# Other places for the modulation blocks and small tables of a conditioned trunk kernel, and the value norm's weight as a column

## The edit

- The eight later `w_ada` blocks stand at other places in the order of loads: behind SC_X, SC_B, GATE_A, U, GATE_B of the first half and SC_C, SC_B, GATE_A of the second (before: behind SC_C, SC_X, SC_B, GATE_A of each half).
- They are weighed in the sections SC_C, SC_B, GATE_A, U, GATE_B of the first half and SC_C, SC_B, GATE_A of the second (before: the first ahead of the sections, then in SC_C, SC_X, SC_B, GATE_B of the first half and SC_C, SC_X, SC_B of the second). The sums over partitions follow U of the first half and GATE_A of the second.
- `w_spatial`, the spatial bias, the rest of `b_ada` and the router's tables are asked for behind later sections.
- `ln_v_g` is no longer broadcast to 128 partitions and multiplied into `HV`. It comes as a column per channel group, and multiplies the spatial product where the spatial bias is added.

```diff
     SPLITS = 2
+    LOADED_AFTER = [(0, SC_X), (0, SC_B), (0, GATE_A), (0, U_), (0, GATE_B), (1, SC_C), (1, SC_B), (1, GATE_A)]
+    WEIGHED_IN = [(0, SC_C), (0, SC_B), (0, GATE_A), (0, U_), (0, GATE_B), (1, SC_C), (1, SC_B), (1, GATE_A)]
+    ADA_LOADED = {at: (1 + n // 4, n % 4) for n, at in enumerate(LOADED_AFTER)}
+    ADA_WEIGHED = {at: (1 + n // 4, n % 4) for n, at in enumerate(WEIGHED_IN)}
+    ADA_SUMMED = {(0, U_): 1, (1, GATE_A): 2}
+    BIAS_ADDED = {(0, GATE_B): 1, (1, U_): 2}
     units = [("ada", 0, q) for q in range(4)] + [("in", V_, h) for h in range(NH)]
...
             units.append(("in", s, h))
-            if i < 4:
-                units.append(("ada", 1 + h, i))
+            if (h, s) in ADA_LOADED:
+                units.append(("ada",) + ADA_LOADED[h, s])
     units += [("out", 0, h) for h in range(NH)]
...
         wsT = tmp[:, 4 * D:5 * D].rearrange("p (g t) -> p g t", g=NG)
-        lng = tmp[:, 5 * D:6 * D]
         late = tmp[:, 6 * D:8 * D]
...
         scm = late[:, 7 * P + 2 * E + 2 * KT:7 * P + 2 * E + 3 * KT]
+        lng = late[:, 7 * P + 2 * E + 3 * KT:7 * P + 2 * E + 4 * KT]
         sig = late[:, 8 * P:8 * P + HALF]
...
         hf = tmp[:, D:3 * D].rearrange("p (k t) -> p k t", t=T)
-        rows = EW[0:7 * KT, HALF:HALF + P]
+        rows = EW[0:8 * KT, HALF:HALF + P]
         row_sum = stat[:, 58:59]
...
         s_x = sem("s_x"); s_rows = sem("s_rows"); s_bada_rest = sem("s_bada_rest"); s_first = [sem(f"s_first{c}") for c in range(PARTS)]; s_ada_top = sem("s_ada_top"); s_aside = [sem(f"s_aside{r}") for r in range(2)]; s_gffn = sem("s_gffn")
-        s_ws = sem("s_ws"); s_bs = sem("s_bs"); s_lng = sem("s_lng"); s_rw = sem("s_rw")
+        s_ws = sem("s_ws"); s_bs = sem("s_bs"); s_rw = sem("s_rw")
         s_bgu = sem("s_bgu"); s_bdn = sem("s_bdn"); s_gfin = sem("s_gfin"); s_out = sem("s_out")
...
                     sp.dma_start(dst, src).then_inc(landed(n)[0], 16)
-                if n == split_units[3]:
+                if n == split_units[4]:
                     sp.wait_ge(modT_done, 4)
                     sp.dma_start(ws_nat, w_spatial[0].rearrange("g t s -> t g s")).then_inc(s_ws, 16)
-                    sp.dma_start(lng, ln_v_g[0].partition_broadcast(P)).then_inc(s_lng, 16)
+                if n == split_units[6]:
                     sp.dma_start(bs_all, b_spatial[0].partition_broadcast(P)).then_inc(s_bs, 16)
-                if n == split_units[3]:
                     for j in range(4):
                         sp.dma_start(mod[32 * j:32 * j + 32, 1:3, :], ba[j][1:3].partition_broadcast(32)).then_inc(s_bada_rest, 16)
-                if n == split_units[5]:
+                if n == split_units[10]:
                     gf = norm_ffn_g[0].rearrange("(j n) -> j n", j=NH)
...
             act.dma_start(rows[5 * KT:7 * KT, :], b_ada[0][0:2 * D].rearrange("(k p) -> k p", p=P)).then_inc(s_rows, 16)
+            act.dma_start(rows[7 * KT:8 * KT, :], ln_v_g[0].rearrange("(k p) -> k p", p=P)).then_inc(s_rows, 16)
             act.wait_ge(cols_ready, 1)
...
             V.tensor_copy(cols[:, :], B[6][:, 0:7 * KT]).then_inc(cols_ready, 1)
+            step(V.tensor_copy(lng, B[6][:, 7 * KT:8 * KT]))
             dve.wait_ge(cols_ready, 1)
...
             split_low(2)
-            weigh(1, 0)
             split_low(3)
...
             step(V.reciprocal(stat[:, VRST:VRST + TA], stat[:, VSTD:VSTD + TA]))
-            dve.wait_ge(s_lng, 16)
-            for a in range(TA):
-                step(V.tensor_scalar(HV[:, a, :], HV[:, a, :], stat[:, NMU + a:NMU + a + 1],
-                                     stat[:, VRST + a:VRST + a + 1], ALU.add, ALU.mult))
-                V.tensor_tensor(HV[:, a, :], HV[:, a, :], lng, ALU.mult).then_inc(v_ready, 1)
+            for a in range(TA):
+                V.tensor_scalar(HV[:, a, :], HV[:, a, :], stat[:, NMU + a:NMU + a + 1],
+                                stat[:, VRST + a:VRST + a + 1], ALU.add, ALU.mult).then_inc(v_ready, 1)
 
...
 
-            dve.wait_ge(s_bs, 16)
             for h in range(NH):
...
                             c = 2 * h + b
+                            dve.wait_ge(s_bs, 16)
                             dve.wait_ge(sp_done, c + 1)
-                            bias = bs_all[:, 4 * h + 2 * b:4 * h + 2 * b + 2, :].unsqueeze(2).broadcast_to([P, 2, TA, P])
-                            V.tensor_tensor(stmp.rearrange("p (t a n) -> p t a n", t=2, a=TA),
-                                            B[6][:, :].rearrange("p (t a n) -> p t a n", t=2, a=TA), bias, ALU.add).then_inc(sp_used, 1)
-                            dve.wait_ge(sp_used, c + 1)
+                            for t in range(2):
+                                g = 4 * h + 2 * b + t
+                                ts = slice(T * t, T * t + T)
+                                V.scalar_tensor_tensor(stmp[:, ts].rearrange("p (a n) -> p a n", a=TA), B[6][:, ts].rearrange("p (a n) -> p a n", a=TA),
+                                                       lng[:, g:g + 1], bs_all[:, g, :].unsqueeze(1).broadcast_to([P, TA, P]),
+                                                       ALU.mult, ALU.add).then_inc(sp_used, 1)
+                            dve.wait_ge(sp_used, 2 * c + 2)
                             dve.wait_ge(sec_act, act_bank(h, s, b))
...
                             V.tensor_tensor(accB[:, two, :], accB[:, two, :], accC[:, two, :], ALU.add).then_inc(m_sum, 1)
-                        if b == 0 and n < 3:
-                            weigh(1 + h, n + 1)
-                        if b == 0 and s == GATE_B and h + 1 < NH:
-                            weigh(2 + h, 0)
-                    if s == U_:
-                        add_bias(1 + h)
+                        if b == 0 and (h, s) in ADA_WEIGHED:
+                            weigh(*ADA_WEIGHED[h, s])
+                    if (h, s) in BIAS_ADDED:
+                        add_bias(BIAS_ADDED[h, s])
                 m_low(h, 1)
...
             keep_warm(WARM_FIRST, B[5])
-            pe.wait_ge(s_rows, 64)
-            TR(B[6][:, 0:7 * KT], rows, ident[0:7 * KT, 0:7 * KT]).then_inc(rowsT_done, 1)
+            pe.wait_ge(s_rows, 80)
+            TR(B[6][:, 0:8 * KT], rows, ident[0:8 * KT, 0:8 * KT]).then_inc(rowsT_done, 1)
 
...
                 else:
-                    pe.wait_ge(sp_used, c)
+                    pe.wait_ge(sp_used, 2 * c)
                 for g in (2 * c, 2 * c + 1):
...
                         spatial(2 * h + 1)
-                    if s == GATE_A:
-                        sum_weighed(1 + h)
+                    if (h, s) in ADA_SUMMED:
+                        sum_weighed(ADA_SUMMED[h, s])
 
...
                         pe.wait_ge(sec_act, act_bank(NH - 1, GATE_B, 1))
-                        pe.wait_ge(sp_used, NG // 2)
+                        pe.wait_ge(sp_used, NG)
                         for q in range(QW):
```

## What the kernel has to compute

```python
# one layer, 256 tokens, width 1024, 32 experts, float32
mod = silu(c) @ w_ada + b_ada          # -> sh_m, sc_m, g_m, sh_f, sc_f, g_f
h   = rms_norm(x, g) * (1 + sc_m) + sh_m
z   = h @ w_in                         # sections sc_x | sc_B | sc_C | u | v | gate_A | gate_B
yA  = sc_B * causal_dwconv3(sc_C * sc_x)
v   = layer_norm(gelu(v)) * ln_v_g     # no bias
s   = tril(w_spatial) @ v + b_spatial  # per group of 128 channels, per chunk of 128 tokens
yB  = gelu(u) * s
x   = x + g_m * ((sigmoid(gate_A) * yA + sigmoid(gate_B) * yB) @ w_out)
h   = rms_norm(x, g_ffn) * (1 + sc_f) + sh_f
x   = x + g_f * moe(h)                 # top 4 of 32 experts, clamped SwiGLU
out = rms_norm(x, g_final)
```

## The kernel as it stood

| what | before |
|---|---|
| time of the profiled execution | 1153.63 us |
| its span | 1151.8 us |
| TensorE busy, share of the span | 957.4 us, 83% |
| VectorE busy | 357.2 us, 31% |
| ScalarE busy | 243.4 us, 21% |
| moved from and to memory | 467.30 MB, mean 406 GB/s |
| TensorE waiting for `wl` (L743) in 40 to 280 us | 4.2 us in two waits, the longest 3.8 us |
| window 76 to 80 us: TensorE busy, granted clock | 0.47 of 4 us, 0.81 |
| windows 80 to 84 and 84 to 88 us: granted clock | 0.50, 0.84 |
| one piece of `wh` by ScalarE (L556), mean | 1719 ns |

### Its profile

One profiled execution on the slowest core, in us unless ns is written; L12 is line 12 of the kernel. 1 busy time (PEld: TensorE's weight loads), 2 busy tenths in 40 slices (PEclk: granted clock), 3 DMA queues, 4 the chain that ended last, 5 costly groups with the idle time before them and its releaser, 6 DMA issues.

```text
span 1151.8 us, 23787 instructions
## 1 busy us (share of the span) xinstructions
PE 957.4 (83%) x9707; PEld 505.7 (44%) x9708; DVE 357.2 (31%) x801; ACT 243.4 (21%) x365; POOL 8.6 (1%) x28
## 2 busy tenths in 40 slices
PE   7989999998986976987888888888876876876784
PEld 5789999743442321433333333443321322331331
DVE  3689796571221111212121121221211211211112
ACT  3435444530110110111111111110100100100112
POOL 0010000000000000000000000000000000000000
PEclk9989999999998998999998999999998998898997
DMA  9999788999999999999999999999999999999996
GB/s 358 377 340 357 293 311 318 412 400 428 427 425 427 426 426 427 426 426 425 425 426 427 427 426 426 427 426 427 426 426 426 427 426 427 427 426 426 427 424 273
DMA packets 62413, 467.30 MB, mean 406 GB/s; under 512 B 5180, under 2 KB 6516, under 8 KB 27572
## 3 DMA queue, kind: packets, MB, share of 16 engines
q1 hardware_dynamic: 62144, 466.65, 98.1%
q10 hardware_dynamic: 244, 0.29, 0.1%
HBM read 465.87 MB, written 1.05 MB: 405 GB/s over the span
## 4 chain that ended last, share of the span: by engine, by line
PE 42%; DMA 40%; SPq 8%; DVE 6%; issue 4%; ACT 1%; PEldq 0%; DVEq 0%; ACTq 0%
PE B L1405 22%; DMA trio<-in_w_down_dram 21%; DMA W<-in_w_down_dram 14%; PE B L1093 10%; SPq L411 4%; PE B L1424 3%; DMA W<-in_w_gate_up_dram 3%; SPq L413 3%; PE B L1414 2%; DVE wl L743 2%; DMA spare<-in_w_ada_dram 2%; PE B L1351 2%; PE B L1357 1%; DMA raw<-in_w_in_dram 1%; DVE spare L793 1%
## 5 line engine op out<-in xcount | busy, mean ns | idle before, releaser
L1405 PE MATMUL B<-W,trio 128*32 128x512 f32 (+1 forms) x4784 | 451.4, 522 | 85.6 <-DMA W<-in_w_gate_up_dram 77.3
L1405 PEld LDWEIGHTS B<-W,trio 128*32 128x32 f32 x4784 | 163.3, 112 | 347.7 <-issue 168.2
L661 ACT ACTIVATE EW<-EW 128x256 f32<-128x256 f32 x46 | 19.2, 416 | 683.1 <-DVE EW L1023 683.1
L1023 DVE TENSOR_SCALAR EW<-B 128x256 f32<-128x256 f32 x46 | 19.5, 425 | 463.9 <-PE B L1405 463.9
L1093 PE MATMUL B<-hh,wh 128*128 128x256 f32 x384 | 110.4, 288 | 4.2 <-DVE wl L743 4.2
L1093 PE MATMUL B<-hl,wh 128*128 128x256 f32 x384 | 109.8, 286 | 0.0
L1093 PE MATMUL B<-hh,wl 128*128 128x256 f32 x384 | 109.7, 286 | 0.0
L1414 PE MATMUL B<-b_gu,trio 128*32 128x512 f32 x368 | 50.4, 616 | 66.6 <-issue 55.2
L743 DVE TENSOR_TENSOR wl<-raw,wh 128x2048 fp32r<-128x2048 f32 (+1 forms) x36 | 73.3, 2074 | 18.2 <-ACT wh L556 17.7
L556 ACT ACTIVATE wh<-raw 128x2048 fp32r<-128x2048 f32 (+1 forms) x36 | 60.2, 1719 | 84.0 <-DMA raw<-in_w_in_dram 53.8
L1093 PEld LDWEIGHTS B<-hh,wh 128*128 128x128 f32 x384 | 74.9, 195 | 4.6 <-issue 4.0
(11 more groups left out here) (245 smaller groups left out, 689.8 us busy)
## 6 DMA issues: line engine op xcount, KB each, us to landing
W<-in_w_gate_up_dram SPq DMA_DIRECT2D x112, 2048.0 KB, 35.2
W<-in_w_down_dram SPq DMA_DIRECT2D x48, 2048.0 KB, 38.4
spare<-in_w_gate_up_dram SPq DMA_DIRECT2D x16, 2048.0 KB, 28.6
trio<-in_w_down_dram SPq DMA_DIRECT2D x15, 2048.0 KB, 41.0
raw<-in_w_in_dram SPq DMA_DIRECT2D x12, 2048.0 KB, 9.5
raw<-in_w_ada_dram SPq DMA_DIRECT2D x9, 2048.0 KB, 9.6
raw<-in_w_in_dram SPq DMA_DIRECT2D x4, 1024.0 KB, 15.7
raw<-in_w_out_dram SPq DMA_DIRECT2D x2, 2048.0 KB, 8.9
```

What stands on the lines that cost most here:

```text
L661: A(sg, gs, ACT.Sigmoid, scale=ALPHA).then_inc(sig_ready, 1)
L1023: V.tensor_scalar(halves(gs), paired(GU[:, 0:QC]), LIMIT, None, ALU.min).then_inc(gmin_ready, 1)
L1405: t = M(o, src[:, k % KQ, CAP * (k // KQ):CAP * (k // KQ) + CAP], w, start=(first and k == 0), stop=(k == KT - 1))
```

## Expected

The prediction took the mixer as bound by TensorE from about 109 us on, with a later mixer ending the kernel later by about as much: 1154 + 42 - 3 = 1193 us, range 1174 to 1205 us.

## Measured

The kernel now needs 4.7% more time.

| what | before | after |
|---|---|---|
| time, median | 1154.3 us (4 runs) | 1208.45 us (4 runs, 1206.95 to 1209.1) |
| ratio after to before, 95% interval | | 1.0468, 1.045 to 1.0486 |
| span of the profiled execution | 1151.8 us | 1206.9 us |
| moved from and to memory | 467.30 MB | 466.78 MB |
| last sum over partitions on TensorE starts | 178.00 us | 229.61 us |

The change costs 54 us. Nearly all of it arises before the experts: the last row is 54.4 us later, and the end of the span 55.1 us.

What follows compares the result with a forecast made beforehand.

Steps and rivals of the forecast that it cites:

- Direction and mechanism: Mixer sections: VectorE weighs, waits for request and landing, then ScalarE piece, splits, products; about 21 us against TensorE's 11.5.
- The start: Start of the mixer: the second `w_ada` block was estimated to be weighed by 94 us.
- The early stall before 80 us: Before 80 us: SC_B arrives sooner, so the 3.8 us stall and the slow clock after it go.
- the six later ones follow at about 21 us each: Mixer, after the second block: six `w_ada` blocks are weighed about 21 us apart, the last ready near 220 us.
- 3 us off: Whole kernel: 3 us deducted for 0.5 MB no longer moved and for transfers that use the pauses.
- the 42 us of delay: Last sum over partitions on TensorE, before at 178.0 us: it waits for the last weighed block, 42 us later.
- The prediction's case for the other side, 1147 us: Landings hidden after all; only the early stall of 4.2 us and some 3 us of slow clock vanish, giving 1147 us.

## Afterwards

### Why the prediction missed its range

The main cause of the outcome: the weights of the sections (`w_in`) and the modulation blocks (`w_ada`) share a ring of three 2 MB places, and in the changed kernel VectorE no longer uses the blocks in the order in which they are asked for. At five sections the place for the next weights is freed by a weighing that stands in the same section as the split of these weights, so VectorE, which runs both in program order, waits 9.9 to 10.3 us each time for the landing and the high part. At a sixth it waits 8.3 us, because the request itself came late. With the blocks weighed about one section earlier, in the order of their loads, and all else as changed but the place of the first sum, the kernel took 1158.7 us instead of 1208.45 us. With only the weighing moved later in the kernel before, and its first sum with it, it took 1187.84 us instead of 1154.79 us.

- **Direction and mechanism: held at five of the six places.** The prediction said that weighing, request, landing, high part, split and the section's products would follow each other in about 21 us, where TensorE needs 11.5 us a section. The weighings of the changed kernel start 20.55, 21.28, 21.97 and 21.71 us apart in the first four stretches, with idle gaps of 9.85 to 10.30 us, and the sixth stretch is 20.64 us.
- **The start: held.** The second block was to be weighed by 94 us; its weighing ends at 93.6 us. The early stall before 80 us is gone, as forecast: TensorE is busy for all of the 60 to 80 us window, at a granted clock of 1.00.
- **The failed step: "the six later ones follow at about 21 us each", so that the last is ready near 220 us.** The fifth of the six stretches took 29.72 us, and the last weighing ended at 229.45 us; this stretch makes 8.7 of the 9.4 us between. The prediction looked at the place that each split needs, and not at the request in front of it: the weights of the second GATE_A had a free place from 171 us on, but SyncE issues in program order and stood at a `w_ada` block that waited for a weighing until 179 us. Then both blocks had to travel, and the landing took 13.78 us instead of 7.85 to 8.24 us. With the last two `w_ada` blocks asked for one section later this stretch was 23.4 us. So 6.3 us of it were the late request; without it the stretch, which holds the work of two sections, still took 2.4 us more than the 21 us. That kernel took 1195.45 us, but the same edit also took away the 10 us wait at the second U, so its 13 us are not the price of the late request alone. The Trainium skill, page "DMA: Bandwidth & Descriptors", section "Anatomy of one DMA — SWDGE (gpsimd) path", says that DMA engines do not wait on semaphores and that any such wait is done by the sequencer that issues. The trace agrees for SyncE: the two requests left at 179.08 and 179.51 us, right behind the weighing.
- **A term left out: the slow clock after the wait.** TensorE stood still for 18.6 us ahead of the last sum. The granted clock of the windows 218 to 224 and 229 to 235 us was 0.50, that is 1.2 GHz, and in 235 to 242 us 0.95. The sum, the spatial product and the product of U took 1.93, 2.01 and 12.49 us, against 0.99, 1.09 and 11.51 us before, at full clock: 2.8 us more.
- **A term that did not come: 3 us off** for data no longer moved and for transfers in the pauses. The first result of the mixer came 54.4 us later and the span was 55.1 us longer, so nothing was won back behind it.
- **The sum again:** the 42 us of delay that the prediction put at the last sum became 51.6 us, 2.8 us of clock came on top, and the deduction of 3 us fell away. The forecast of 1193 us was 15 us short, and the range, which ended at 1205 us, 3 us.
- **The prediction's case for the other side, 1147 us,** asked that the landings be hidden and only the early stall vanish. The tables and the column alone, with loads and weighing as before, gave 1151.67 us, a gain of 0.28%. With the new loads and the blocks used in order, where VectorE's waits before splits were near those of before, it was 1158.7 us.

What stays open: the last 4.3 us of the kernel that uses its blocks in order. Its trace shows where 3.8 us of them arise: TensorE waits 8.6 us at the first sum over partitions for VectorE's weighings, and the granted clock is 0.74 in the window 100 to 120 us. No run moved that sum alone, so it is not shown that these 3.8 us can be had back.

### What to carry to other kernels

In a ring of buffers, list for each place who frees it, who needs it next, and where both stand in the program of the engine that does both. Where the free and the use of the next block stood in one step here, the whole transfer was exposed; one step of distance was worth about 50 us. The list must follow the issuing queue as well: a request whose place had been free since 171 us left only at 179 us here, behind one whose place was not. The Trainium skill, page "DMA: Bandwidth & Descriptors", section "Rules for kernel authors", advises to issue a DMA early, do compute, and wait on its semaphore late. The trace agrees: where the request came late, VectorE stood idle for about 10 us, at five of the eight weighings.

### What the runs showed of the hardware

A 2 MB block with no other block ahead of it landed 7.85 to 8.24 us after its request where VectorE waited for it in the changed kernel. With one more 2 MB block asked for just ahead of it, the landing took 13.78 us, and 12.3 to 13.9 us in five such pairs of the kernel with only the weighing put back. So a block just ahead added about 5 to 6 us, which is less than a second whole landing.

After TensorE had stood still for 18.6 us, its granted clock was 0.50, and the sum over partitions took 1.93 us instead of 0.99 us. After a wait of 8.6 us, in the kernel that uses its blocks in order, the same sum took 1.93 us as well.
